# The attention block moved behind the second head group, a longer second recurrence, another order of the output quads

## What was changed

The attention query block (`aq`) moves from the fifth to the eighth place, behind the second head group's keys, queries and values. Attention's steps move with it: they began at chunk 47, nine chunks into recurrence 1, and now begin at chunk 86, sixteen chunks into recurrence 2. Recurrence 2 begins at chunk 70 instead of 74 and still ends at 124, so its 30 steps are spread over 54 chunks instead of 50. The output quads go conv, heads 1, attention, heads 2 instead of attention, conv, heads 1, heads 2. The extra weight buffers in the normed input's tiles come free one block earlier, since the last block that needs them whole ends earlier. Attention gets buffers of its own for its probabilities and its output, as its old ones are used by the conv mixer at that time.

```diff
-QUADS = [1, 0, 2, 3]
+QUADS = [0, 2, 1, 3]
 ...
             ("gk", gd_k), ("gq", gd_q), ("gv", gd_v),
+            ("gk", gd_k + NB), ("gq", gd_q + NB), ("gv", gd_v + NB),
             ("aq", at_q),
-            ("gk", gd_k + NB), ("gq", gd_q + NB), ("gv", gd_v + NB),
             ("cc", conv_w), ("cx", 2 * conv_w), ("cb", 0),
 ...
-    WHOLE_END, TAIL_END = 8 * (D // P // KPC), 10 * (D // P // KPC)
-    W_RINGS = [(0, WR), (66, 8), (90, 10)]
+    WHOLE_END, TAIL_END = 7 * (D // P // KPC), 10 * (D // P // KPC)
+    W_RINGS = [(0, WR), (60, 8), (90, 10)]
 ...
-    AT_KV, AT_AQ, AT_CC, AT_CX, AT_CB, AT_Z = 0, 4, 8, 9, 10, 11
-    CONV_BLOCKS = [1, 2, 3, 5, 6, 7]
+    AT_KV, AT_AQ, AT_CC, AT_CX, AT_CB, AT_Z = 0, 7, 8, 9, 10, 11
+    CONV_BLOCKS = [1, 2, 3, 4, 5, 6]
 ...
-    GDN_SPAN = [30, 50]
-    GDN_START = [4 * CPB + 6, 8 * CPB + 10]
-    SILU_AT = [4 * CPB + 2, 8 * CPB + 5]
+    GDN_SPAN = [30, 54]
+    GDN_START = [4 * CPB + 6, 8 * CPB + 6]
+    SILU_AT = [4 * CPB + 2, 7 * CPB + 2]
 ...
-    ROWS_AT = [A_ROWS + 4, GDN_START[1] - 12]
+    ROWS_AT = [A_ROWS + 4, GDN_START[1] - 8]
 ...
-    A_HEADS = GDN_START[0] + 9
+    A_HEADS = GDN_START[1] + 16
 ...
+        att_o_sb = att_q
+        att_p_sb = sb("att_p_sb", [P, 2, S])
 ...
-        probs = tiles(flat(fm_a[:]), 2)
+        probs = att_p_sb[:]
+        att_squares = q_sq[0]
 ...
                         if kv == 0:
 
-                            pe.wait_ge(gdn_comb, 1)
+                            pe.wait_ge(gdn_comb, 2)
 ...
-                    if i:
-                        pe.wait_ge(att_ln, 3)
```

More of the change, by code:

```diff
@@ L655, in side_work @@
                     act.wait_ge(blk_turned, AT_AQ + 1)
-                    act.activation(own_sq[:], pair_ps(AT_AQ)[:, 0:OW], ACT.Square).then_inc(att_sq, 1)
+                    act.activation(att_squares[:], pair_ps(AT_AQ)[:, 0:OW], ACT.Square).then_inc(att_sq, 1)
                 if c == A_Q + 3:
-                    inverse_root(main[:, AT_AQ % 2, 1, 0:OW], own_sq[:], 1.0 / DA, att_sum, 2, att_ln, att_rs)
+                    inverse_root(main[:, AT_AQ % 2, 1, 0:OW], att_squares[:], 1.0 / DA, att_sum, 2, att_ln, att_rs)
                 for kv in range(KV):
@@ L671, in side_work @@
                         act.wait_ge(att_o, kv + 1)
-                        act.activation(fm_b[:, 2 * kv:2 * kv + 2],
+                        act.activation(att_o_sb[:, 2 * kv:2 * kv + 2],
                                        side[:, 3, 0:2 * OWN].rearrange("p (r q) -> p r q", r=2),
@@ L676, in side_work @@
                     act.wait_ge(att_oe, KV)
-                    act.activation(own_sq[:], flat(fm_b[:]), ACT.Square).then_inc(att_sq, 1)
+                    act.activation(att_squares[:], flat(att_o_sb[:]), ACT.Square).then_inc(att_sq, 1)
                 if c == A_NORM + 2:
-                    inverse_root(side[:, 3, 0:OW], own_sq[:], 1.0 / DA, att_sum, 3, att_ln, att_rs)
+                    inverse_root(side[:, 3, 0:OW], att_squares[:], 1.0 / DA, att_sum, 3, att_ln, att_rs)
                 if c == A_NORM + 3:
-                    mixed(CT, fm_b[:], AO, att_on, 1)
+                    mixed(CT, att_o_sb[:], AO, att_on, 1)
                 for n, b in enumerate(CONV_BLOCKS):
@@ L974, in side_work @@
                     dve.wait_ge(att_rs, 2)
-                    dve.scalar_tensor_tensor(flat(att_q[:]), pair_ps(AT_AQ)[:, 0:OW], cols_b[:, QG:QG + 1], own_sq[:],
+                    dve.scalar_tensor_tensor(flat(att_q[:]), pair_ps(AT_AQ)[:, 0:OW], cols_b[:, QG:QG + 1], att_squares[:],
                                              ALU.mult, ALU.mult).then_inc(att_qk, 1)
@@ L1004, in side_work @@
                     dve.wait_ge(att_rs, 3)
-                    dve.tensor_tensor(flat(fm_b[:]), flat(fm_b[:]), own_sq[:], ALU.mult).then_inc(att_on, 1)
+                    dve.tensor_tensor(flat(att_o_sb[:]), flat(att_o_sb[:]), att_squares[:], ALU.mult).then_inc(att_on, 1)
                 if c == A_NORM + 3:
-                    mixed(0, CT, fm_b, AO)
+                    mixed(2, CT, att_o_sb, AO)
                 for i in (1, 0):
@@ L1066, in side_work @@
                 if c == after(AT_CB) + 5:
-                    mixed(1, 0, fm_b, CO)
+                    mixed(0, 0, fm_b, CO)
                 for i in range(2):
@@ L1076, in side_work @@
                     if c == Z_AT[i] + 1:
-                        mixed(2 + i, 2 * CT + CT * i, tiles(silu_z(i), CT), None)
+                        mixed(1 + 2 * i, 2 * CT + CT * i, tiles(silu_z(i), CT), None)
             def half_of_inverse(i, l):
@@ L1339, in side_work @@
                     pe.wait_ge(att_sq, 2)
-                    pe.matmul(main[:, AT_AQ % 2, 1, 0:OW], pair_ones[:], own_sq[:],
+                    pe.matmul(main[:, AT_AQ % 2, 1, 0:OW], pair_ones[:], att_squares[:],
                               start=True, stop=True).then_inc(att_sum, 1)
@@ L1379, in side_work @@
                     pe.wait_ge(att_sq, 3)
-                    pe.matmul(side[:, 3, 0:OW], pair_ones[:], own_sq[:], start=True, stop=True).then_inc(att_sum, 1)
+                    pe.matmul(side[:, 3, 0:OW], pair_ones[:], att_squares[:], start=True, stop=True).then_inc(att_sum, 1)
                 for i in range(2):
```

## The program it belongs to

```python
h = rms_norm(x, norm1_g)
proj = h @ w_in            # 2048 columns in, blocks of 512: cb cc cx | aq ak av | gq gk gv gz | gb ga
yc = group_rms_norm(cb * causal_conv3(cc * cx))                       # 512 wide
ya = head_rms_norm(sliding_window_attention(aq, ak, av, sinks))       # 8 heads of 64, 2 key heads
q, k, v = silu(causal_conv4(gq, gk, gv))                              # 8 heads of 128
yg = rms_norm(gated_delta_rule(q, k, v, gb, ga)) * silu(gz)           # 1024 wide
x = x + concat(yc, ya, yg) @ w_out
x = x + relu(rms_norm(x) @ w_up) ** 2 @ w_down
```

## The kernel as it stood

| | |
|---|---|
| time, 8 cores, median of 3 | 688.89 us |
| profiled execution, slowest core (core 3) | 686.0 us (cores 675.4 to 686.0 us) |
| granted TensorE clock, mean of core 3 | 0.943 |
| TensorE busy | 568.1 us (83%) |
| VectorE busy | 533.0 us (78%) |
| ScalarE busy | 407.6 us (59%) |
| GpSimd busy | 170.2 us (25%) |
| read from HBM | 174.94 MB |

### One profiled run, no edit

How to read it: one execution, slowest core, us unless ns; L and a number is a source line. 1 busy time by engine, 2 the same in 40 slices (tenths; PEclk the granted TensorE clock), 3 DMA queues, 4 the chain that set the end, 5 groups by cost and what they waited for, 6 DMA issues and landing times.

```text
span 686.0 us, 7404 instructions; the slowest of 8 cores (675.4 to 686.0 us)
## 1 busy us (share of the span) xinstructions
PE 568.1 (83%) x2589; PEld 426.4 (62%) x2589; DVE 533.0 (78%) x600; ACT 407.6 (59%) x529; POOL 170.2 (25%) x152
## 2 busy tenths in 40 slices
PE   5997979988997976787879998777778787867877
PEld 5885856876886755666657865445455454544545
DVE  3788888788659799788875488787878787878886
ACT  3845466242447832556465377675767677766765
POOL 8842745353218346634200000000000000000000
PEclk9999999999999999899976799999999999999999
DMA  8985976443464865567997599999999999999994
GB/s 222 268 250 153 290 243 193 152 154 123 127 216 144 258 207 214 183 188 242 249 333 260 155 307 344 327 332 335 317 328 336 332 324 330 328 330 328 329 327 167
DMA packets 50885, 175.71 MB, mean 256 GB/s; under 512 B 5852, under 2 KB 8240, under 8 KB 50784
## 3 DMA queue, kind: packets, MB, share of 16 engines
q1 hardware_dynamic: 49648, 172.38, 77.7%
q10 hardware_dynamic: 736, 2.65, 1.6%
q0 software_dynamic: 464, 0.21, 0.1%
HBM read 174.94 MB, written 0.28 MB: 255 GB/s over the span
## 4 chain that ended last, share of the span: by engine, by line
DMA 35%; PE 28%; DVE 23%; ACT 8%; issue 5%; POOL 1%; SPq 1%; ACTq 0%; POOLq 0%; DVEq 0%
DMA raw<-in_weights 31%; DVE w_lo L851 10%; DVE h_lo L851 5%; PE main L1208 5%; PE main L1209 4%; PE main L1210 4%; ACT w_hi L546 4%; ACT h_hi L546 2%; DMA raw<-in_w_kv 2%; PE main L1214 2%; DMA buf<-gate_rows 2%; PE main L1215 2%; PE side L1496 1%; DVE buf L1081 1%; PE side L1214 1%
## 5 line engine op out<-in xcount | busy, mean ns | idle before, releaser
L851 DVE TENSOR_TENSOR w_lo<-raw,w_hi 128x1024 fp32r<-128x1024 f32 x198 | 273.5, 1393 | 74.8 <-ACT w_hi L546 72.7
L546 ACT ACTIVATE w_hi<-raw 128x1024 fp32r<-128x1024 f32 x198 | 207.0, 1056 | 64.9 <-DMA raw<-in_weights 52.4
L851 DVE TENSOR_TENSOR h_lo<-raw,h_hi 128x1024 fp32r<-128x1024 f32 x97 | 124.5, 1297 | 30.4 <-ACT h_hi L546 29.8
L546 ACT ACTIVATE h_hi<-raw 128x1024 fp32r<-128x1024 f32 x97 | 101.8, 1056 | 37.8 <-DMA raw<-in_weights 35.9
L1208 PE MATMUL main<-w_hi,h_hi 128*128 128x512 f32 (+1 forms) x220 | 88.8, 404 | 9.9 <-DVE w_lo L851 8.8
L1214 PE MATMUL side<-w_hi,h_own 128*128 128x512 f32 x152 | 68.5, 451 | 21.2 <-DVE w_lo L851 20.6
L1210 PE MATMUL main<-w_hi,h_lo 128*128 128x512 f32 (+1 forms) x220 | 84.1, 382 | 0.0
L1209 PE MATMUL main<-w_lo,h_hi 128*128 128x512 f32 (+1 forms) x220 | 84.0, 382 | 0.0
L1215 PE MATMUL side<-w_lo,h_own 128*128 128x512 f32 x152 | 62.8, 413 | 0.0
L1214 PE MATMUL main<-w_hi,mix 128*128 128x512 f32 x116 | 52.5, 453 | 9.5 <-DVE w_lo L851 9.3
L1214 PEld LDWEIGHTS side<-w_hi,h_own 128*128 128x128 f32 x152 | 30.7, 202 | 47.6 <-DVE w_lo L851 42.4
(11 more groups left out here) (302 smaller groups left out, 858.9 us busy)
## 6 DMA issues: line engine op xcount, KB each, us to landing
raw<-in_weights SPq DMA_DIRECT2D x320, 512.0 KB, 6.7
raw<-in_w_kv SPq DMA_DIRECT2D x8, 272.0 KB, 11.0
buf<-gate_rows ACTq DMA_DIRECT2D x4, 512.0 KB, 7.1
x_sb<-in_x SPq DMA_DIRECT2D x3, 512.0 KB, 8.9
x_sb<-in_x SPq DMA_DIRECT2D x2, 256.0 KB, 3.9
x_sb<-in_x ACTq DMA_DIRECT2D x1, 512.0 KB, 10.4
out<-buf SPq DMA_DIRECT2D x2, 128.0 KB, 1.7
band<-in_mask POOLq DMA_DIRECT2D x1, 128.0 KB, 8.7
```

What stands on the lines that cost most here:

```text
L546: act.activation(parts(c)[0], raw_tiles(c), ACT.Copy).then_inc(hi_ready, 1)
L851: dve.tensor_tensor(w_l, raw_tiles(c), w_h.bitcast(F32), ALU.subtract).then_inc(lo_ready, 1)
```

## Measured

Change in run time: +1.7%.

The changed kernel takes 699.52 us (median of 4 runs, 695.5 to 701.52) against 688.75 us for the kernel before on the same chip: ratio 1.0166, 95% interval 1.0129 to 1.0202. It is slower by 10.8 us.

A forecast was written before the change was run, and what follows sets the result against it. TensorE was taken to bound 120 to 220 us, VectorE and its chain 240 to 340 us, and DMA share was 0.98 from 400 us. 688.9 - 8.5 (attention 4.5, query block about 4) + 5 = 685.4 us, range 679.5 to 691.5.

The forecast's parts named there:

- Attention's 4.5 us on TensorE come out of the first stretch.: From 120 to 220 us, where TensorE bounds: taking out attention's turns, values, scores and norm sum saves 4.5 us.
- The light query block under the last third of the first recurrence gives about 4 us more.: Query block, moved from around 100 to 120 us: about 4 us of the recurrence's products fall into idle TensorE time.
- Attention gives back 5 us, its VectorE work, in the later stretch.: Beside the second recurrence, where VectorE has least room: attention's 4.6 us of VectorE work moves in, 5 us taken back.
- From 240 to 340 us VectorE and its chain bound.: Conv, gates and output beside the second recurrence: VectorE busy 86.5 of 100 us against TensorE's 77.5, so VectorE limits.
- Time won before 400 us passes straight through.: From 400 us, DMA share 0.98: weights still to be read stay the same, so earlier gains reach the end.
- TensorE's clock may move the time a few us.: Clock granted at 0.91 from 240 to 340 us and 0.96 from 400 us: a few us either way.
- The strongest way to slower: Chunks 86 to 103: attention's chain meets conv mixer and recurrence, projections stall, first stretch gains nothing; about 692 us, slower 0.25.
- The second recurrence's four extra chunks help.: Second recurrence: four extra chunks help against attention's added VectorE work, though VectorE's total doesn't shrink; no separate size given.

## Afterwards

### Why the prediction was wrong

The forecast was 685.4 us, from 679.5 to 691.5 us, and faster was the likelier side; the kernel takes 699.5 us, ratio 1.0166 (1.0129 to 1.0202). The main cause is that attention's chain of steps, which passes between three in-order engines one to two chunks at a time, was laid into the second recurrence. Two stretches tell the story: the first, from the end of the first group's values to the end of the seventh block after attention's keys, and the later one, from the second conv input to the end of the output product. In the kernel before, with attention moved there, its buffers and the order of the output quads with it and no block moved, the time grew by a ratio of 1.0099 (1.0064 to 1.0135): 4.1 us won in the first stretch and 12.8 us lost in the later one, 11.8 of them before the output product began, where the quads' order can't act yet. With attention's steps spread over twice as many chunks in the changed kernel, the same work cost a ratio of only 1.0057 (1.0033 to 1.0080) against 1.0166.

- "Attention's 4.5 us on TensorE come out of the first stretch." Right in mechanism and nearly in size. With attention's head steps left out of the kernel before, the first stretch fell from 110.3 to 106.5 us; with attention moved and the blocks left in place, to 106.2 us. The sum itself was short: its view began at 150 us and missed the first key head's scores at 138.5 us. Scores take 2.2 us, not 1.1, and attention 5.6 us of TensorE in all.
- "The light query block under the last third of the first recurrence gives about 4 us more." This step failed, in its sign. It took TensorE's idle time in the query block's old place (4.3 of 20 us) as room for the recurrence's products; there TensorE had waited for VectorE's splits (4.8 us from 93 to 113 us), and VectorE was busy 17.3 of the 20 us. The recurrence is a chain between TensorE and VectorE, and what it needs in a chunk is the round trip, not the products alone. In the changed kernel TensorE waited 9.4 of 27 us for it (4.5 + 3.0 + 1.9 us) beside the query block's light matmuls, with VectorE's convolution and squares for the second group in the same chunks; which of the two weighs more no run tells. The query block took 26.2 us there against 21.1 us in its old place. The stretch came out at 110.2 us, against 106.2 us with attention moved and the query block left in its place: 4.0 us lost instead of 4 us won. So the 8.5 us expected from attention and the query block together became 0.1.
- "Attention gives back 5 us, its VectorE work, in the later stretch." This term was mis-sized, and for a reason: it counted work on the fullest engine. (By the same short view that work was taken as 4.6 us; over the whole of attention it is 6.0 us.) Attention cost 11.8 us there: the stretch took 129.8 us with its head steps and 118.0 us without. Spread wider it cost 2.8 us (120.8), less than its work, so 9.0 us go with how its steps are placed. The longest wait, 6.8 us of TensorE, did not carry attention's name at all: the z block's copy stood on ScalarE behind attention's exponential, which waited 5.2 us for VectorE. With the steps spread wider, ScalarE waited longer at its exponentials (9.5 us against 7.6), but the z block's copy stood ahead of the long one, and TensorE did not wait for it.
- "From 240 to 340 us VectorE and its chain bound." Half right: its 86.5 us busy of 100 was read as a full engine, but with more work in the stretch its busy time fell to 78.3 us. It was the chain.
- "Time won before 400 us passes straight through." Right in the main, and it held for time lost: the output's end came 14.0 us later at the median core, the last MLP block 12.8 us later, the slowest core 10.8 us later.
- "TensorE's clock may move the time a few us." It didn't make the loss: 0.90 against 0.91 from 240 to 340 us, 0.95 against 0.96 from 400 us.
- The strongest way to slower was named: attention's chain meeting the conv mixer and the recurrence, with TensorE waiting in order, and the first stretch giving nothing back. It was put at 692 us, and slower as a whole had a chance of 0.25; the mechanism was the real one, 7.5 us short in size. Its detail, the meeting with the conv mixer, is not needed: with attention eight chunks later, past most of the conv mixer, the later stretch took as long (129.3 us) and the kernel's ratio was 1.0229 (1.0161 to 1.0296).
- "The second recurrence's four extra chunks help." They brought nothing: with the recurrence put back to 50 chunks, the changed kernel stood at 1.0136 (1.0087 to 1.0184) and its output ended 2.9 us earlier, a difference that the intervals do not resolve.

What is left open: how the rest of the loss beyond attention's move divides. Attention moved alone gives 1.0099, with the query block moved too and the recurrence at 50 chunks 1.0136, and the whole change 1.0166; each of the last two steps is smaller than the intervals, and only the first has a place in the trace (the first stretch, 106.2 us against 109.6). The two kernels without attention's head steps differ by a ratio of 1.0136 in time, but by only 6.0 us (0.9%) at the output's end, 3.4 us of it in the first stretch.

### What to carry to other kernels

When side work is hung on the chunks of a stream, price a move by the round trips that it puts between in-order engines, and not by its busy time alone: look at what stands behind each of its waits in the queue of every engine it touches. A wait of ScalarE of 6.0 us did not delay the z block's copy that stood ahead of it; one of 5.2 us, with the copy behind it, held TensorE up for 6.8 us. Leave chunks between a producer's step and its consumer's, and beware of a light block beside a chain: here it took 26.2 us in place of 21.1. In the stretch where no engine was above nine tenths busy and the transfers weren't either, adding 6.0 us of VectorE's work cost 11.8 us.

### What the runs showed of the hardware that was not expected

In the changed kernel a four-part VectorE product of 128x64 elements took 3.59 us, with parts of 273 to 2389 ns, while GpSimd split a weight chunk of 128x1024 from SBUF in 2.42 us; the slow part ended as the split did, at 289.6 us. The square of the keys, 128x1024, took 3.40 us beside a GpSimd split of 2.70 us that began 0.4 us before it. Even operations of 128x2 elements did so: with attention moved alone, two of VectorE's took 1.23 and 1.26 us where they take 0.15 and 0.16 us in the changed kernel, and they ended at 264.81 and 266.31 us, as two GpSimd operations on 128x512 elements did (264.79 and 266.29 us). Both stood on the chain for which ScalarE waited 6.61 us. So a small operation on a critical chain can last as long as a GpSimd instruction, and a quarter of the weight splits on GpSimd is not free for the chains of VectorE. No run took GpSimd's work away, so what it costs as a whole isn't known from here.
